# The moving-block group's rotated keys: 32x32 transposes on VectorE and partition copies on GpSimd in place of TensorE transposes

**Profiler page.** How to read it: one execution, slowest core, us unless ns; L and a number is a source line. 1 busy time by engine, 2 the same in 40 slices (tenths; PEclk the granted TensorE clock), 3 DMA queues, 4 the chain that set the end, 5 groups by cost and what they waited for, 6 DMA issues and landing times.

```text
span 578.8 us, 8312 instructions
## 1 busy us (share of the span) xinstructions
PE 568.6 (98%) x3108; PEld 467.2 (81%) x3108; DVE 376.8 (65%) x495; ACT 293.9 (51%) x419; POOL 228.1 (39%) x452
## 2 busy tenths in 40 slices
PE   8999999999999999999999999999999999999996
PEld 5868777888888889888888887778888888898884
DVE  5889965947746747265597987567746746634632
ACT  7575664755454453253456746675554454425420
POOL 1100001416797797810120100034197797796000
PEclk9999999999999999999999999999999999999999
DMA  8953633538654550568266443407575555352701
GB/s 304 389 194 126 237 146 110 191 107 299 242 192 179 209 190 35 213 267 307 82 241 209 159 164 127 183 29 282 186 269 179 201 200 178 131 216 82 285 1 72
DMA packets 18584, 107.31 MB, mean 185 GB/s; under 512 B 2800, under 2 KB 3056, under 8 KB 7024
## 3 DMA queue, kind: packets, MB, share of 16 engines
q1 hardware_dynamic: 18544, 106.78, 50.0%
HBM read 105.72 MB, written 1.05 MB: 184 GB/s over the span
## 4 chain that ended last, share of the span: by engine, by line
PE 81%; DVE 11%; ACT 4%; issue 2%; DMA 1%; DVEq 0%; SPq 0%; POOLq 0%; POOL 0%; ACTq 0%
PE bank L1177 75%; DVE w_l L792 4%; PE bank L1217 3%; DVE bank L901 2%; ACT work L614 2%; PE bank L1202 1%; PE bank L1269 1%; PE bank L1242 1%; DMA raw<-in_w_blocks 1%; DVE work L923 1%; ACT w_h L543 1%; DVE work L854 1%; DVE work L876 1%; DVE work L877 1%; DVE top L901 1%
## 5 line engine op out<-in xcount | busy, mean ns | idle before, releaser
L792 DVE TENSOR_TENSOR w_l<-raw,w_h 128x2048 fp32r<-128x2048 f32 x90 | 206.5, 2303 | 119.3 <-ACT w_h L543 119.2
L1177 PE MATMUL bank<-w_h,actT_h 128*128 128x512 f32 (+1 forms) x600 | 230.3, 384 | 0.1
L543 ACT ACTIVATE w_h<-raw 128x2048 fp32r<-128x2048 f32 x90 | 172.1, 1915 | 113.8 <-PE bank L1177 94.6
L1177 PE MATMUL bank<-w_h,actT_l 128*128 128x512 f32 (+1 forms) x600 | 225.6, 376 | 0.0
L1177 PE MATMUL bank<-w_l,actT_h 128*128 128x512 f32 (+1 forms) x600 | 225.2, 375 | 0.0
L501 POOL COPY work<-work 32x128 f32<-32x128 f32 (+1 forms) x384 | 184.9, 482 | 75.4 <-DVE work L984 59.6
L1177 PEld LDWEIGHTS bank<-w_h,actT_h 128*128 128x128 f32 x600 | 113.0, 188 | 23.1 <-issue 2.7
L1177 PEld LDWEIGHTS bank<-w_h,actT_l 128*128 128x128 f32 x600 | 112.9, 188 | 20.7
L1177 PEld LDWEIGHTS bank<-w_l,actT_h 128*128 128x128 f32 x600 | 113.1, 189 | 18.8
L488 POOL TENSOR_TENSOR norms<-norms,constants 128x1 f32<-128x1 f32 x8 | 2.1, 257 | 148.7 <-ACT bank L640 148.7
L1177 PE MATMUL bank<-w_h,fT_h 128*128 128x512 f32 x160 | 49.4, 390 | 0.0
(11 more groups left out here) (77 smaller groups left out, 405.2 us busy)
## 6 DMA issues: line engine op xcount, KB each, us to landing
raw<-in_w_blocks SPq DMA_DIRECT2D x90, 1024.0 KB, 4.8
bias<-in_b_in SPq DMA_DIRECT2D x8, 256.0 KB, 5.5
raw<-in_w_blocks SPq DMA_DIRECT2D x3, 512.0 KB, 8.1
x<-in_x SPq DMA_DIRECT2D x2, 512.0 KB, 9.7
gain_b<-in_g_attn_post SPq DMA_DIRECT2D x2, 512.0 KB, 7.3
bias<-in_g_ffn_pre SPq DMA_DIRECT2D x2, 512.0 KB, 5.6
gain_b<-in_g_ffn_post SPq DMA_DIRECT2D x2, 512.0 KB, 5.8
work<-in_x_first_transposed SPq DMA_DIRECT2D x1, 516.0 KB, 3.4
```

The costliest lines, as they stand in the source:

```text
L543: nc.scalar.activation(w["h"][:, slot(b), :], raw[:, r, :], ACT.Copy).then_inc(hi_ready, 1)
L792: nc.vector.tensor_tensor(w["l"][:, slot(b), :], raw[:, slot(b, RAW), :], w["h"][:, slot(b), :].bitcast(F32), ALU.subtract).then_inc(lo_re ...
L1177: ins = nc.tensor.matmul(bank[BANK_OF[name]][:, 0:n], left[s][:, at + k, tokens(t)], right[r][:, k, c * BANK:c * BANK + n], start=first an ...
```

**Starting point.**

| | us |
|---|---|
| median of 3 runs (range) | 583.12 (581.28 to 583.34) |
| the profiled execution | 580.63 |
| its span | 578.8 |
| PE busy | 568.6 (98%) |
| DVE busy | 376.8 (65%) |
| ACT busy | 293.9 (51%) |
| POOL busy | 228.1 (39%) |
| share of the chain that ended last: PE, DVE, ACT | 81%, 11%, 4% |

**Task.**

```python
h = rms_norm(x, g_attn_pre)
proj = jnp.einsum('bsd,de->bse', h, w_in) + b_in
mq, mk, mv, sq, sk, sv = jnp.split(proj, SPLIT_OFFSETS, axis=-1)
mq, mk = apply_rope(mq, cos, sin), apply_rope(mk, cos, sin)   # per head: x1*c - x2*s, x2*c + x1*s
sq, sk = apply_rope(sq, cos, sin), apply_rope(sk, cos, sin)
mo = rms_norm(moba_attention(mq, mk, mv), g_moba_out)         # logits of query head h with key head h
so = rms_norm(swa_sink_attention(sq, sk, sv, sinks), g_swa_out)
x = x + rms_norm(concatenate([mo, so]) @ w_out, g_attn_post)
h = rms_norm(x, g_ffn_pre)
x = x + rms_norm((silu(h @ w_gate) * (h @ w_up)) @ w_down, g_ffn_post)
```

**Patch.** For chunk 2 (MoBA keys) PE's eight transposes per layer and ACT's two copies to kT go. DVE turns the 32x32 squares of the rotated tile instead (square_k) into a part of gain_b, and GpSimd copies 16 pieces of 32 partitions x 128 elements per tile to their place in kT (cross_k). Its first set of copies stands in GpSimd's queue before the norm of the SWA output of tile 0, the second after it. The load of gain_b (g_attn_post) is issued after block 11 and after both sets of copies, where it was issued after block 6.

```diff
@@ -149,8 +149,7 @@
         for r in range(3):
             HOLDS[4 + j] += [("scores", g, r, j), ("pt", g, r, j)]
     HOLDS[4 + j].append(("ht", 1, j, 1))
-HOLDS[6] += [("ht", 0, 0, 0), ("qk", 0, 0), ("qk", 1, 0), ("qk", 0, 1), ("qk", 1, 1), ("qk", 2, 0), ("qk", 2, 1),
-             ("qk", 3, 0), ("qk", 3, 1), ("mix", SWA, 0), ("mix", SWA, 1), ("mix", MOBA, 0), ("mix", MOBA, 1),
+HOLDS[6] += [("ht", 0, 0, 0), ("qk", 0, 0), ("qk", 1, 0), ("qk", 0, 1), ("qk", 1, 1), ("qk", 3, 0), ("qk", 3, 1), ("mix", SWA, 0), ("mix", SWA, 1), ("mix", MOBA, 0), ("mix", MOBA, 1),
              ("ht", 1, 0, 0)]
 HOLDS[7] += [("ht", 0, 1, 0), ("pv", SWA, 0), ("pv", SWA, 1), ("pv", MOBA, 0), ("pv", MOBA, 1), ("ht", 1, 1, 0)]
 BANK_OF = {name: b for b in range(8) for name in HOLDS[b]}
@@ -195,6 +194,7 @@
         silu = [work[:, 6 + t, :] for t in range(T)]
         f = [work[:, 8 + t, :] for t in range(T)]
         squares = [work[:, 2 + t, :] for t in range(T)]
+        k_squares = [gain_b[:, t * GROUP:(t + 1) * GROUP] for t in range(T)]
         crossed = [work[:, 4 + t, :] for t in range(T)]
         v = {MOBA: sb("v_moba", [P, T, GROUP]), SWA: sb("v_swa", [P, T, KV])}
         qT = {g: sb(f"qT_{g}", [P, 4, SEQ]) for g in (MOBA, SWA)}
@@ -262,6 +262,8 @@
         eps_added = sem("eps_added")
         half_ready = sem("half_ready")
         squares_ready = [sem(f"squares_ready{t}") for t in range(T)]
+        k_squares_ready = sem("k_squares_ready")
+        k_crossed = sem("k_crossed")
         crossed_in = [sem(f"crossed_in{t}") for t in range(T)]
         f_hi_ready = sem("f_hi_ready")
         f_lo_ready = sem("f_lo_ready")
@@ -389,8 +391,6 @@
                         place_free(rows_ready, ROWS.done(L, (0, 1)))
                         sp.dma_start(gain_a[:, 0:GROUP], broadcast(g_moba[L], GROUP)).then_inc(gain_a_in, 16)
                         sp.dma_start(gain_a[:, GROUP:D], broadcast(g_swa[L], GROUP)).then_inc(gain_a_in, 16)
-
-                        sp.dma_start(gain_b[:], broadcast(g_attn_post[L], D)).then_inc(gain_b_in, 16)
                     if b == 7:
                         projected(L, 0, 1)
                         load_bias(L, 2)
@@ -400,6 +400,8 @@
                     if b == 11:
                         projected(L, 2, 1)
                         load_bias(L, 4)
+                        place_free(k_crossed, T * (L + 1))
+                        sp.dma_start(gain_b[:], broadcast(g_attn_post[L], D)).then_inc(gain_b_in, 16)
                     if b == 15:
                         projected(L, 4, 1)
                         sp.dma_start(gain_ffn, broadcast(g_ffn_pre[L], D)).then_inc(gain_ffn_in, 16)
@@ -502,11 +504,29 @@
                                                     squares[t][32 * i:32 * i + 32, j * n:(j + 1) * n])
                 ins.then_inc(crossed_in[t], 1)
 
+            def cross_k(L, t):
+
+                pool.wait_ge(k_squares_ready, T * L + t + 1)
+                if t == 0:
+                    pool.wait_ge(rstd_x_ready, R_X.done(L, (0, 1)))
+                else:
+                    pool.wait_ge(rstd_o_ready, R_O.done(L, (SWA, 0)))
+                square = k_squares[t].rearrange("p (i c b) -> p i c b", i=4, b=32)
+                for a in range(4):
+                    for c in range(4):
+                        at = t * P + 32 * a
+                        ins = nc.gpsimd.tensor_copy(kT[MOBA][32 * c:32 * c + 32, :, at:at + 32],
+                                                    square[32 * a:32 * a + 32, :, c, :])
+                ins.then_inc(k_crossed, 1)
+                pool.wait_ge(k_crossed, T * L + t + 1)
+
             pool.wait_ge(const_ready, 8)
             rms_x(0, 0, 0)
             rms_x(0, 0, 1)
             for L in range(depth):
+                cross_k(L, 0)
                 rms_o(L, SWA, 0)
+                cross_k(L, 1)
                 rms_o(L, SWA, 1)
                 rms_o(L, MOBA, 0)
                 rms_o(L, MOBA, 1)
@@ -597,7 +617,7 @@
 
                 b = BANK_OF["qk", ci, t]
                 act.wait_ge(full[b], HELD[b].done(L, ("qk", ci, t)))
-                dst = (kT[SWA], qT[SWA], kT[MOBA], qT[MOBA])[ci]
+                dst = {0: kT[SWA], 1: qT[SWA], 3: qT[MOBA]}[ci]
                 n = dst.shape[1]
                 nc.scalar.activation(dst[:, :, tokens(t)], bank[b][:, 0:n * P].rearrange("p (i n) -> p i n", i=n),
                                      ACT.Copy).then_inc(drained[b], 1)
@@ -696,10 +716,8 @@
                     after(L, 4)
                 sum_o(L, SWA, 0)
                 keep_probsT(L, SWA, 1)
-                keep_qk(L, 2, 0)
                 exps(L, SWA, 2)
                 sink_exps(L, 1)
-                keep_qk(L, 2, 1)
                 keep_probsT(L, SWA, 2)
                 after(L, 5)
                 keep_qk(L, 3, 0)
@@ -865,8 +883,11 @@
                     dve.wait_ge(tables_in, 32)
                 if (ci, t) in ((2, 1), (3, 0), (3, 1)):
                     past = {(2, 1): (1, 0), (3, 0): (1, 1), (3, 1): (2, 0)}[ci, t]
-                    held = BANK_OF[("qk", *past)]
-                    dve.wait_ge(full[held], HELD[held].done(L, ("qk", *past)))
+                    if past == (2, 0):
+                        dve.wait_ge(k_squares_ready, T * L + 1)
+                    else:
+                        held = BANK_OF[("qk", *past)]
+                        dve.wait_ge(full[held], HELD[held].done(L, ("qk", *past)))
                 dve.wait_ge(drained[b], HELD[b].done(L, ("proj", ci, t)) + 1)
                 whole = [P, heads, 2, half]
                 c = cos[:, t, :].unsqueeze(1).unsqueeze(1).broadcast_to(whole)
@@ -881,6 +902,11 @@
                                         ALU.subtract)
                 nc.vector.tensor_tensor(dst[:, :, :, half:HEAD], straight[:, :, :, half:HEAD], crossed[:, :, :, 0:half],
                                         ALU.add).then_inc(rotated, 1)
+
+            def square_k(L, t):
+
+                dve.wait_ge(rotated, turned(L, (2, t)))
+                nc.vector.transpose(k_squares[t], roped[2, t]).then_inc(k_squares_ready, 1)
 
             def maxima(L, g, r):
                 t, pairs = ROUNDS[r]
@@ -1018,6 +1044,7 @@
                     normalise(L, SWA, 0)
                     maxima(L, SWA, 1)
                     project(L, 2, 0)
+                    square_k(L, 0)
                 else:
                     project(L, 0, 0)
                     lo(L, 3)
@@ -1030,10 +1057,12 @@
                     maxima(L, SWA, 0)
                     project(L, 1, 1)
                     project(L, 2, 0)
+                    square_k(L, 0)
                     after(L, 2)
                     normalise(L, SWA, 0)
                     maxima(L, SWA, 1)
                 project(L, 2, 1)
+                square_k(L, 1)
                 if L:
                     after(L, 3)
                 project(L, 3, 0)
@@ -1231,8 +1260,11 @@
                 t, pairs = ROUNDS[r]
                 keys = P * (t + 1)
                 last_q, last_k = (("qk", 1, t), ("qk", 0, t)) if g == SWA else (("qk", 3, t), ("qk", 2, t))
-                for name in (last_q, last_k):
-                    landed(L, name)
+                landed(L, last_q)
+                if g == SWA:
+                    landed(L, last_k)
+                else:
+                    pe.wait_ge(k_crossed, T * L + t + 1)
                 for j in range(2):
                     claim(L, ("scores", g, r, j))
                 for n, i in enumerate(pairs):
@@ -1348,12 +1380,10 @@
                 probs_transposed(L, SWA, 1, 0)
                 multiply(L, 0, 6, (1,))
                 probs_transposed(L, SWA, 1, 1)
-                qk(L, 2, 0)
                 values(L, SWA, 1, 0)
                 values(L, SWA, 1, 1)
                 scores(L, SWA, 2)
                 multiply(L, 1, 5)
-                qk(L, 2, 1)
                 multiply(L, 1, 6, (0,))
                 probs_transposed(L, SWA, 2, 0)
                 probs_transposed(L, SWA, 2, 1)
```

**Predicted.** The prediction took TensorE to pace most of the span, with VectorE carrying layer 0's chain from about 33 to 68 us. It summed 583.1 + 1.4 (layer 0) + 0.4 (layer 1) = 584.9 us, range 580.5 to 589.

**Outcome.** Change in run time: +0.95%.

The changed kernel takes 587.53 us (median of 6 runs, 586.11 to 590.21), where the kernel before took 582.31 us beside it (580.82 to 583.34). The ratio is 1.0095, with a 95% interval of 1.0066 to 1.0125: slower by 5.2 us.

What follows compares the result with a forecast made beforehand.

Steps and rivals of the forecast that it cites:

- VectorE has no idle time in layer 0, so the squares come on top: Layer 0, ahead of tile 1's second sliding-window maximum: VectorE's transposes add 1.5 us; the layer's net is +1.4 us.
- What TensorE saves in layer 0 it spends waiting: Layer 0: the 0.9 us TensorE saves through removed transposes becomes waiting, so it doesn't shorten the layer.
- GpSimd's copies cost nothing: Copies take 8.3 us per tile; layer 0's first set and norm end just before the scaling, the second early: no cost.
- +0.4 us in layer 1: Layer 1: TensorE gains 0.9 us, part of VectorE's delay reaches it; net +0.4 us, between -0.9 and +1.5.
- The way to a slower end: Layer 0: copies of 0.7 us end near 60.4 us, scaling waits some 2 us: 588 us; over 0.5% slower: chance 0.25.

**Why the prediction was right in direction and too small in size.**

The forecast was 584.9 us, most likely within 0.5%, with a range of 580.5 to 589. Measured were 587.53 us, 0.95% slower: inside the range, but 2.6 us above the forecast, and the likeliest case didn't come. The step itself missed by more: the forecast added 1.8 us to a kernel before of 583.1, and 5.2 us came on top of 582.31.

The main cause of the measured outcome: the change takes work from TensorE, which had 0.9 us per layer to gain, and puts work on and beside VectorE in the stretch of the attention half where VectorE has no idle time. Take as a stage the time from a layer's first row maxima to its first maxima of the MoBA group. In layer 0 VectorE's two square transposes alone delayed the stage by 1.03 us and GpSimd's sixteen copies per tile alone by 0.87 us. Together they leave TensorE idle for 1.7 to 2.0 us while it waits for the exponentials, and behind such a gap its clock fell to half, for another 0.9 us in layer 0 (1.5 us in an execution where it fell in layer 1). So layer 0 cost 2.00 + 0.89 us in the profiled execution, and layer 1 1.65 us and 0.64 of a late load. With useless matmuls in both gaps the clock stayed up and the ratio to the kernel before was 1.0062 in place of 1.0095 (intervals of 1.0045 to 1.0079 and 1.0066 to 1.0125; the stage times of the traces separate them more sharply).

- **"VectorE has no idle time in layer 0, so the squares come on top": right, a little too large.** The sum had 1.5 us of VectorE and 1.4 for the layer; on the kernel before, the squares alone moved the stage of layer 0 by 1.03 us.
- **"What TensorE saves in layer 0 it spends waiting": right.** Its gap ahead of the transposes of the exponentials grew from 0.04 to 2.01 us, and with the clock at full speed layer 0 still cost 2.00 us.
- **"GpSimd's copies cost nothing": this step failed.** It asked when the copies would be done and who waits for them, and there it held: nobody waited, and the scaling behind the norm had no idle time before it. But the copies and most of VectorE's instructions that read two tiles in SBUF lengthen each other: a product of the rotation took 753 ns in the mean and not 685, a copy up to 2331 ns and not 291. On an engine without idle time ten such instructions, each 0.03 to 0.10 us longer, add up to the 0.87 us of layer 0 with the copies alone.
- **The clock: a missing term.** The sum took every matmul at its length in the profile before. Six matmuls behind the gap took 2.56 us in place of 1.39. The scores came late by that, and VectorE, which had no idle time there before, waited 0.82 us for them; with the gap filled that wait was gone.
- **"+0.4 us in layer 1": mis-sized.** It measured 1.65 us with the clock at full speed and all loads in time. The delay reached TensorE whole, since in the kernel before the last exponential of that round ended at 340.10 us and TensorE began to transpose at 340.11; VectorE's 1.37 us of idle time came behind that wait. Another 0.64 us of the profiled execution was a late load of the bias, which kernels without the moved load show as well.
- **The way to a slower end (slow strided copies, the scaling waits for the norm, 588 us)** has the time nearly right and the mechanism wrong for this kernel, so that the nearness is luck: the first sixteen copies took 7.3 us, not 11. Only when both squares were put behind the maximum did the scaling wait, 0.78 us.

What stays open: whether the load of the bias was late by chance; why the clock fell behind gaps of 1.55, 1.71 and 2.01 us and not behind 1.33, 1.54 (with both squares behind the maximum) and 1.74; and how layer 1's 1.65 us divide, since the squares and the pieces measured alone there both carry the late load; with it taken off they are 0.95 and 0.18 us, and 0.5 us are left without a name.

**What to carry to other kernels.**

Before work is moved off the busiest engine, ask stage by stage which engine has no idle time: here TensorE was 98% busy over the span, and yet VectorE set the pace where the change acts. Price an engine that runs beside a saturated one not only by when it ends but by what its instructions add to the other's, as two of the four steps after the bias in a rotation grew by 10 and 17% in the mean beside GpSimd's copies. And a wait of TensorE of 1.5 to 2 us can cost more than its length, as three of five did here: read the granted clock of the stretch behind it.

**What the runs showed of the hardware.**

- The clock of TensorE fell to half behind gaps of 1.55, 1.71 and 2.01 us in three of the seven profiled executions of changed kernels, fell about 1.4 to 1.7 us after TensorE had started again, and stayed down some 3 us. Behind gaps of 1.54 and 1.74 us it stayed at 1.00. With seven matmuls of 0.23 us put into the gap of layer 0 it stayed at 1.00 and the stage was 0.9 us shorter, though TensorE had more to do.
- The changed kernel's six runs are in the order of their mean granted clock: 0.988 (590.21 us), 0.993 (588.56 and 588.09), 0.996 (586.97 and 586.53), 0.997 (586.11). The opening is part of it: in the profiled one the clock was 0.58 between 12 and 16 us, behind waits of 0.98 and 0.33 us for ScalarE.
- GpSimd's small instruction on one column, 192 ns in the median, took 2.11 us beside a VectorE subtraction of two SBUF tiles of 128x2048 (2.31 us). The Trainium skill's "SBUF — State Buffer", section "Who interferes with whom", calls it an exclusive lock of a shared pair of ports, which the second to issue waits out; for GpSimd's side the trace agrees. VectorE's side grew in layer 0, beside the copies alone, by 0.03 to 0.10 us per instruction, less than one whole copy of 0.29 us, and not at all in the subtraction of the rotation.
